# One ones-matmul of the delta-rule head loop issued one step earlier on TensorE

**Profiler page.** One profiled execution on the slowest core, in us unless ns is written; L12 is line 12 of the kernel. 1 busy time (PEld: TensorE's weight loads), 2 busy tenths in 40 slices (PEclk: granted clock), 3 DMA queues, 4 the chain that ended last, 5 costly groups with the idle time before them and its releaser, 6 DMA issues.

```text
span 1420.2 us, 18545 instructions
## 1 busy us (share of the span) xinstructions
PE 1389.6 (98%) x6729; PEld 1139.5 (80%) x6729; DVE 751.5 (53%) x1112; ACT 592.5 (42%) x928; POOL 0.2 (0%) x4
## 2 busy tenths in 40 slices
PE   7799999999899999999999999999999999999998
PEld 5688888888678888888887777778888888888886
DVE  6577777777464344343455643356543343434555
ACT  5455455455344233242345554554442231423342
POOL 0000000000000000000000000000000000000000
PEclk9899999999999999999999999999999999999999
DMA  4321322321133333333334311112433333332323
GB/s 150 78 62 58 71 59 59 74 74 45 59 108 103 102 92 103 90 89 103 90 104 137 100 45 47 57 45 75 163 90 104 89 105 89 103 103 89 91 87 104
DMA packets 42338, 124.09 MB, mean 87 GB/s; under 512 B 3952, under 2 KB 12720, under 8 KB 41776
## 3 DMA queue, kind: packets, MB, share of 16 engines
q1 hardware_dynamic: 33472, 117.08, 27.5%
q10 hardware_dynamic: 8816, 6.33, 2.2%
HBM read 119.17 MB, written 4.23 MB: 87 GB/s over the span
## 4 chain that ended last, share of the span: by engine, by line
PE 94%; DVE 2%; ACT 2%; issue 1%; DMA 1%; SPq 0%; ACTq 0%; DVEq 0%
PE acc L306 26%; PE acc L308 26%; PE acc L307 25%; PE ps L421 3%; PE ps L441 2%; PE ps L643 2%; PE ps L627 1%; PE ps L659 1%; DVE wl L281 1%; PE ps L401 1%; DMA raw<-in_weights 1%; ACT wh L275 1%; PE ps L671 0%; PE ps L464 0%; PE ps L387 0%
## 5 line engine op out<-in xcount | busy, mean ns | idle before, releaser
L306 PE MATMUL acc<-xh,wh 128*128 128x512 f32 x1008 | 416.5, 413 | 10.4 <-DVE xl L1776 8.3
L308 PE MATMUL acc<-xh,wl 128*128 128x512 f32 x1008 | 395.4, 392 | 0.0
L307 PE MATMUL acc<-xl,wh 128*128 128x512 f32 x1008 | 394.6, 391 | 0.0
L281 DVE TENSOR_TENSOR wl<-raw,wh 128x1024 fp32r<-128x1024 f32 x208 | 253.9, 1221 | 70.3 <-ACT wh L275 67.1
L275 ACT ACTIVATE wh<-raw 128x1024 fp32r<-128x1024 f32 x208 | 217.3, 1049 | 173.9 <-DMA raw<-in_weights 167.2
L306 PE MATMUL acc<-yh,wh 128*128 128x512 f32 x624 | 244.4, 392 | 7.1 <-DVE h L1557 5.6
L308 PE MATMUL acc<-yh,wl 128*128 128x512 f32 x624 | 242.9, 389 | 0.0
L307 PE MATMUL acc<-yl,wh 128*128 128x512 f32 x624 | 242.8, 389 | 0.0
L306 PEld LDWEIGHTS acc<-xh,wh 128*128 128x128 f32 x1008 | 190.7, 189 | 50.1 <-DVE wl L281 8.6
L308 PEld LDWEIGHTS acc<-xh,wl 128*128 128x128 f32 x1008 | 190.2, 189 | 41.2
L307 PEld LDWEIGHTS acc<-xl,wh 128*128 128x128 f32 x1008 | 190.9, 189 | 37.5 <-issue 4.3
(11 more groups left out here) (233 smaller groups left out, 1173.9 us busy)
## 6 DMA issues: line engine op xcount, KB each, us to landing
raw<-in_weights SPq DMA_DIRECT2D x208, 512.0 KB, 3.5
work<-rows ACTq DMA_DIRECT2D x16, 256.0 KB, 7.1
h<-in_xT SPq DMA_DIRECT2D x4, 512.0 KB, 6.2
proj<-work ACTq DMA_DIRECT2D x2, 1024.0 KB, 4.3
work<-proj SPq DMA_DIRECT2D x2, 1024.0 KB, 7.2
outT<-h SPq DMA_DIRECT2D x8, 256.0 KB, 2.6
cst<-in_cst SPq DMA_DIRECT2D x1, 640.0 KB, 4.1
work<-in_pT SPq DMA_DIRECT2D x1, 512.0 KB, 5.5
```

The source lines that it names most:

```text
L281: nc.vector.tensor_tensor(wl[u.const % 4][:], raw[u.const % 2][:], wh[u.const % 4][:].bitcast(F32), ALU.subtract).then_inc(lo_done, 1)
L306: nc.tensor.matmul(dst[:], hi, mh[:, k, :], start=(n == 0), stop=False)
L307: nc.tensor.matmul(dst[:], hi, ml[:, k, :], start=False, stop=False)
L308: mm = nc.tensor.matmul(dst[:], lo, mh[:, k, :], start=False, stop=(n == KT - 1))
```

**Starting point.**

| | us |
|---|---|
| median of 3 runs | 1423.04 |
| lowest and highest | 1422.02, 1423.54 |
| the profiled execution's own time | 1422.02 |
| its span in the profile | 1420.2 |
| TensorE busy (PE) | 1389.6, 98% |
| VectorE busy (DVE) | 751.5, 53% |
| ScalarE busy (ACT) | 592.5, 42% |
| TensorE's share of the chain that ended last | 94% |

**Task.**

```python
def gated_deltanet(h, w_in, conv_w, a_log, dt_bias, o_norm_g, w_out):
    proj = h @ w_in
    ...
    sol = lax.linalg.triangular_solve(tri, rhs, left_side=True, lower=True, unit_diagonal=True)
    ...
    _, o = lax.scan(step, S0, xs)
    o = o.transpose(1, 0, 3, 2, 4).reshape(bsz, L, GDN_HEADS, GDN_DV)
    o = rmsnorm(o, o_norm_g) * jax.nn.silu(gate.astype(f32).reshape(bsz, L, GDN_HEADS, GDN_DV))
    return o.reshape(bsz, L, GDN_V).astype(h.dtype) @ w_out
```

**Modification.**

`pe_norm` of the head before is issued behind the matmuls of `x(2)` and no longer behind those of `tx(2)`. The two unit steps that follow `x(2)` in passes 2 to 7 (one in pass 8), and `tx(2)` itself, now come behind it in TensorE's order. Its matmuls, its waits and all that the other engines issue stay as they are.

```diff
@@ -424,6 +424,8 @@
                             last = nc.tensor.matmul(ps[0][lo:, c * HD:(c + 1) * HD], ch(Lt, c)[0:HD, lo:],
                                                     ch(Ti, c)[0:HD, 0:HD], start=True, stop=True)
                     last.then_inc(x_d, 1)
+                    if n == 2 and past:
+                        pe_norm(pe, b)
                 return step
 
             def tx(n):
@@ -445,8 +447,6 @@
                             last = nc.tensor.matmul(ps[2][0:m, c * HD:(c + 1) * HD], Xs[HD:, c * HD:c * HD + m],
                                                     ch(TT, c)[HD:, HD:], start=True, stop=True)
                     last.then_inc(tx_d, 1)
-                    if n == 2 and past:
-                        pe_norm(pe, b)
                 return step
```

**Forecast.** The prediction took TensorE as the bound where the change acts, and summed stalls of 8.3 us in passes 2 to 7 and 1.05 us in pass 8 to 9.4 us: 1432.4 us, range 1429.0 to 1435.0.

**Outcome.** New time over old: 1.0064, so slower.

| | before | after |
|---|---|---|
| median, us | 1423.13 (4 runs) | 1432.35 (4 runs) |
| lowest to highest, us | 1422.02 to 1423.54 | 1431.48 to 1432.53 |
| the profiled execution: time, span, us | 1422.02, 1420.2 | 1432.37, 1430.6 |

The ratio is 1.0064, with a 95% interval of 1.0047 to 1.0083: slower by 9.2 us.

What follows compares the result with a forecast made beforehand.

Steps and rivals of the forecast that it cites:

- TensorE is the bound: Where the change acts: TensorE's matmuls busy for all 41.00 us of a pass, VectorE 30.92, so a stall adds time.
- The stall in passes 2 to 7: TensorE behind x(2), waiting for VectorE's addition: 184.72 to 186.11 in pass 4, 1.39 us a pass, 8.3 us in all.
- the way from VectorE's end to TensorE's load: From VectorE's end to a waiting load of TensorE: about 0.06 us, taken from 349.69 to 349.75.
- Pass 8: Stall behind x(2) from 349.04 to 350.35, 1.31 us, less tx(2)'s wait of 0.26 us: 1.05 us.
- the 0.26 us given back: In pass 8 the wait of tx(2), 0.26 us, was to go, reducing the cost of the 1.31 us stall.
- VectorE would stay ahead of `x(3)`: VectorE gets tx(2) later, but was said to have the slack to stay ahead of x(3); no size given.
- the addition can't come sooner: In pass 4 the addition runs 185.37 to 186.05, behind VectorE's masked copy of x(2), so it was held fixed.
- The sum: Added time over passes 2 to 7 (8.3 us) and pass 8 (1.05 us): 9.4 us.
- ScalarE's Ln would gain nothing from an earlier sum: Ln starts at 188.63 without idle time before it, held by ScalarE's own order, so an earlier sum doesn't start it earlier.
- The way to the other side: TensorE's later waits, above all pass 8 and output projection, shrink by more than the stalls cost: about 1421 us; faster at 0.02.

**Why the prediction was right, and where its sum was off.**

The main cause of the 9.2 us is a wait of TensorE for VectorE's addition: it cost 1.45 us in each of six passes and 1.28 us in a seventh. A pass computes one head; in it TensorE goes through steps `x(2)`, `tx(2)`, `x(3)` of a triangular solve, with projection work (unit steps) between them. The change put the norm's matmul, which needs the addition, to the point where TensorE finishes `x(2)`, and VectorE made the addition behind a copy of the same `x(2)`. In pass 4 of the changed kernel the loads of `x(2)` end at 188.01 us, the addition ends at 189.27 us and the norm's load starts at 189.40 us: 1.38 us in which TensorE loads nothing. With the addition moved up, into time in which VectorE was idle, and TensorE's order left as changed, the kernel took 1423.02 us, against 1423.13 before and 1432.35 after the change. With only the wait behind `x(2)` and the matmul back in its old place it took 1434.22 us.

- That TensorE is the bound, so that a stall is added to the end, was right. In a stretch of 41.00 us, about a pass, it was busy for 41.00 us before and for 39.81 us after. The chain that ended last, by engine, on the page of the kernel after:

```profile
PE 94%; DVE 3%; ACT 2%; issue 1%; DMA 1%; SPq 0%; ACTq 0%; DVEq 0%
```

  Before the change it had VectorE at 2%: the addition has entered the chain, with 0.69 us in pass 4.
- The stall in passes 2 to 7 was put at 1.39 us; the traces show 1.45 us from `x(2)` to `x(3)`. The term that was too small is the way from VectorE's end to TensorE's load: 0.06 us were taken, from another wait in the last pass, and the norm's load came 0.13 us behind the addition. With a bare wait in the norm's place the way was 0.06 us, and the pass lost 1.38 us.
- Pass 8, the last, was put at 1.05 us: a stall of 1.31 us less 0.26 us given back, since the loads of `tx(2)` would no longer have to wait. It lost 1.28 us from the first matmul of `x(2)` to that of `x(3)`. The stall was as forecast, 1.31 us; the 0.26 us given back is the step that failed. That wait was on weight loads, and matmuls issued earlier covered it: before the change the first matmul of `tx(2)` started 0.24 us behind the one ahead of it, as in pass 4, where its loads did not wait (0.23 us). With the addition moved up, when neither the stall nor this wait was there, the pass took 4.14 us, against 4.23 us before.
- That VectorE would stay ahead of `x(3)` held in pass 4 of the loop, where two unit steps stand ahead of `x(3)`. In the last pass, with one, the loads of `x(3)` waited 0.20 us for VectorE's update; its first matmul still started 0.23 us behind the one ahead of it.
- That the addition can't come sooner holds for VectorE's order alone. Moved up, it ran at 180.20 us in pass 4, 3.1 us ahead of `x(2)` (183.34).
- The sum was 9.4 us. The traces of the two kernels show 9.98 us in the seven passes, and the medians differ by 9.2 us. The two terms that were off came out too small, by about 0.4 us over the six passes and 0.2 us in the last. That the forecast, 1432.4 us, met the median to 0.1 us is therefore in part luck: the executions of one kernel scatter by more than the 0.6 us between sum and trace.
- That ScalarE's Ln would gain nothing from an earlier sum was right in the changed kernel. It starts 2.57 us behind the end of the addition in pass 4 after (189.27 to 191.84) and 2.58 us before (186.05 to 188.63), with no idle time just ahead of it: ScalarE's own order holds it, and what stands ahead of it there begins with an instruction that waits for the same addition (2.56 us idle in both).
- The way to the other side, that TensorE's later waits would shrink because the other engines run on during the stalls, didn't come about. The three waits of TensorE between the head loop and the MLP are 1.52, 2.25 and 3.31 us before and 1.52, 2.23 and 3.30 us after.

The size of the wait sets the cost: with one unit step between `x(2)` and the norm the norm's load waited 0.93 us in pass 4, the pass lost 0.76 us and the kernel took 1427.39 us; with two it waited 0.23 us, the pass lost 0.06 us and the kernel took 1422.74 us, not to be told from before.

The Trainium skill, Perfetto Trace Analysis, "Optimization Strategy", advises to take the engine that limits a stretch, find the gaps in it, and find the instruction whose semaphore ends each. This case's trace agrees: the gap of 1.38 us on the weight loads leads to the addition on line 1530, and moving that one instruction brought the time back to 1423.02 us.

**What to carry to other kernels.**

When an instruction that needs another engine moves up in a full queue, compare two times in the trace before: when the queue gets there, and when its input is done. The difference, with the way from one engine to the other, is what the move costs in each pass if the queue's engine is the bound (1.45 us in six passes here, 1.28 us in the last). An instruction of a full queue belongs behind work that covers that difference; or the producer moves up, if its engine has idle time ahead (1.00 us on VectorE here). A wait that a trace shows on weight loads is not all time to be won: the 0.26 us of `tx(2)` in the last pass were covered by matmuls issued earlier, and their end gave back at most 0.09 us.

**What the runs showed of the hardware.**

The way from VectorE's end to TensorE's next load was not one number. In the loop it was 0.13 us ahead of the norm's matmul, which has two waits (189.27 to 189.40), and 0.06 us in the run that put one bare wait ahead of a unit step (187.80 to 187.86); ahead of the norm in the last pass, outside the loop, it was 0.05 us, with two waits as well (359.33 to 359.38). Which part of it is the second wait and which the loop was not tried. The label differed too: ahead of the norm in the loop the profile put the load's idle time down to "issue", in the other two places to VectorE's addition.

Behind a unit step the first weight load ran 0.23 us ahead of its matmul (`tx(2)` in pass 4 before the change: 185.99 and 186.22). A wait of the loads of that size did not hold up the matmul: with two unit steps between `x(2)` and the norm the norm's loads waited 0.23 us, and its matmul started 0.23 us behind the one ahead of it (184.90 to 185.13).

A smaller wait was not always time won. In the run with two unit steps between, the 3.3 us wait ahead of the MLP fell to 1.65 us. The windows that end with it, first of the kernel before, then of this run:

```profile
389.00:404.20 15.20, 11.16 (x48) 8.96 (x49) 10.59 (x15) 7.10 (x11) 0.00 (x0) 1.00 0.54 172
```

```profile
388.80:403.95 15.15, 12.75 (x48) 10.13 (x49) 10.60 (x15) 7.10 (x11) 0.00 (x0) 0.89 0.55 174
```

The same 48 matmuls were busy for 12.75 in place of 11.16 us at a mean granted clock of 0.89 (1.00 before); from 391 to 393 us it was 0.50, the lower of its two levels. The stretch took the same time, 15.15 and 15.20 us, since VectorE's addition on line 1557 ended the wait in both. TensorE's wait just ahead of this work was 2.25 us in both, and why the clock fell in one of them is not shown.
